# Eight gate units moved behind the last key unit, memory row sums on ScalarE, and five raw buffers in a hybrid attention block

**Profiler page.** One profiled execution on the slowest core, in us unless ns is written; L12 is line 12 of the kernel. 1 busy time (PEld: TensorE's weight loads), 2 busy tenths in 40 slices (PEclk: granted clock), 3 DMA queues, 4 the chain that ended last, 5 costly groups with the idle time before them and its releaser, 6 DMA issues.

```text
span 933.4 us, 8893 instructions; the slowest of 8 cores (924.2 to 933.4 us)
## 1 busy us (share of the span) xinstructions
PE 780.0 (84%) x3422; PEld 615.1 (66%) x3422; DVE 698.6 (75%) x511; ACT 592.2 (63%) x503; POOL 91.9 (10%) x87
## 2 busy tenths in 40 slices
PE   5999998999999985598997898777777777777766
PEld 4777887878888864486785676566565555555544
DVE  3577668677776777987873788877778777778877
ACT  4756564556555678366764587677677667665664
POOL 3340002000000005301120500000000000000000
PEclk9999999999999998799997889999999999899998
DMA  7667885757777778599998689999999999999994
GB/s 189 227 222 280 265 275 205 253 221 234 256 258 244 251 233 304 208 323 330 341 341 303 226 268 334 341 351 325 342 344 345 322 343 343 338 331 341 344 323 180
DMA packets 41514, 268.43 MB, mean 288 GB/s; under 512 B 4864, under 2 KB 5632, under 8 KB 9984
## 3 DMA queue, kind: packets, MB, share of 16 engines
q1 hardware_dynamic: 41184, 267.80, 84.7%
q10 hardware_dynamic: 288, 0.06, 0.0%
HBM read 267.32 MB, written 0.52 MB: 287 GB/s over the span
## 4 chain that ended last, share of the span: by engine, by line
DMA 30%; PE 28%; DVE 18%; ACT 13%; issue 8%; POOL 1%; SPq 1%; ACTq 0%; DVEq 0%; POOLq 0%
DMA raw<-w_stream 17%; DMA late_raw<-w_stream 12%; DVE w_lo L827 10%; ACT w_hi L576 9%; PE light_ps L1207 6%; PE light_ps L1208 5%; PE heavy_ps L1136 3%; PE heavy_ps L1138 3%; PE heavy_ps L1137 3%; DVE late_lo L827 2%; DVE mem_both L1063 2%; PE heavy_ps L1119 1%; DMA raw<-x_t 1%; PE heavy_ps L1121 1%; PE heavy_ps L1120 1%
## 5 line engine op out<-in xcount | busy, mean ns | idle before, releaser
L827 DVE TENSOR_TENSOR w_lo<-raw,w_hi 128x2048 fp32r<-128x2048 f32 (+1 forms) x143 | 312.5, 2194 | 131.2 <-ACT w_hi L576 130.9
L576 ACT ACTIVATE w_hi<-raw 128x2048 fp32r<-128x2048 f32 (+1 forms) x143 | 256.1, 1803 | 142.0 <-PE light_ps L1208 75.0
L827 DVE TENSOR_TENSOR w_lo<-late_raw,w_hi 128x2048 fp32r<-128x2048 f32 (+1 forms) x78 | 157.8, 2045 | 36.6 <-ACT w_hi L576 36.6
L1207 PE MATMUL light_ps<-w_hi,act 128*128 128x512 f32 x312 | 134.3, 431 | 51.9 <-DVE w_lo L827 49.7
L576 ACT ACTIVATE w_hi<-late_raw 128x2048 fp32r<-128x2048 f32 (+1 forms) x78 | 133.1, 1712 | 40.0 <-DMA late_raw<-w_stream 37.0
L1208 PE MATMUL light_ps<-w_lo,act 128*128 128x512 f32 x312 | 128.1, 410 | 0.0
L1207 PEld LDWEIGHTS light_ps<-w_hi,act 128*128 128x128 f32 x312 | 61.6, 197 | 79.5 <-DVE w_lo L827 65.2
L1207 PE MATMUL light_ps<-w_hi,h 128*128 128x512 f32 x192 | 76.1, 396 | 2.6 <-DVE w_lo L827 2.6
L1207 PE MATMUL light_ps<-w_hi,hidden 128*128 128x512 f32 x132 | 57.7, 437 | 23.5 <-DVE w_lo L827 23.4
L1208 PE MATMUL light_ps<-w_lo,h 128*128 128x512 f32 x192 | 75.0, 390 | 0.0
L1208 PEld LDWEIGHTS light_ps<-w_lo,act 128*128 128x128 f32 x312 | 61.9, 198 | 11.6
(11 more groups left out here) (229 smaller groups left out, 1305.6 us busy)
## 6 DMA issues: line engine op xcount, KB each, us to landing
raw<-w_stream SPq DMA_DIRECT2D x150, 1024.0 KB, 8.1
late_raw<-w_stream SPq DMA_DIRECT2D x91, 1024.0 KB, 16.3
raw<-w_stream SPq DMA_DIRECT2D x16, 256.0 KB, 8.2
raw<-x_t SPq DMA_DIRECT2D x3, 1024.0 KB, 6.1
late_raw<-w_stream SPq DMA_DIRECT2D x12, 256.0 KB, 16.3
raw<-mem_t SPq DMA_DIRECT2D x2, 1024.0 KB, 11.0
raw<-x_t SPq DMA_DIRECT2D x4, 256.0 KB, 8.2
x<-x_own SPq DMA_DIRECT2D x1, 512.0 KB, 15.6
```

What stands on the lines that cost most here:

```text
L576: return nc.scalar.activation(dst, src, ACT.Copy, **kw)
L827: return nc.vector.tensor_tensor(dst, a, b, op)
L1207: mm(dst, tokens, hi, start=k == 0, stop=False)
```

**Timings so far.**

- time, median of 3 runs: 934.68 us (934.01 to 981.54)
- span of the profiled execution, slowest core: 933.4 us
- spans of the 8 cores: 924.2 to 933.4 us, granted clock 0.947 to 0.959
- busy: TensorE, VectorE, ScalarE, GpSimd: 780.0, 698.6, 592.2, 91.9 us
- HBM read: 267.32 MB, 287 GB/s over the span
- chain that ended last: DMA 30%, PE 28%, DVE 18%, ACT 13%, issue 8%

**Computes.**

```python
h = rmsnorm(x, norm_mix_g)
q_a, k_a, v_a, q_b, k_b, v_b = split(h @ w_in)              # 1024, 256, 256, 1024, 1024, 1024 columns
q_a, k_a = rope(q_a, positions), rope(k_a, positions)
o_a = swa_sink_attention(q_a, k_a, v_a, sinks)              # chunks of 64, window 128
o_b = stick_breaking_attention(q_b, k_b, v_b)               # 16 heads, strictly causal, all keys
y_a, y_b = o_a @ w_branch_a, o_b @ w_branch_b
gates = sigmoid(h @ w_gate + b_gate)                        # 2 x 2048 columns
x = x + (gates[0] * y_a + gates[1] * y_b) @ w_out
hc, mem_n = rmsnorm(x, norm_cross_g), rmsnorm(mem, norm_mem_g)
x = x + memory_cross_attention(hc, mem_n, w_xq, w_xkv, w_xo)  # 4 heads of 128, 256 memory tokens
hf = rmsnorm(x, norm_ffn_g)
x = x + (silu(hf @ w_gate_half) * (hf @ w_up_half)) @ w_down  # hidden width 5632
return rmsnorm(x, final_norm_g)
```

**Patch.** The light unit behind quarter 1 of each key pair is left out, so eight gate units (the blocks gate 6 and 7) come behind the last key pair. The memory also comes in natural layout, in two extra 1 MB loads ahead of key pairs 1 and 2; ScalarE squares it with a row sum (`accum_out`), and GpSimd's squares, the two matmuls over them and the POOL part of the raw buffer's release are gone. Gate bias is added by VectorE as it empties the PSUM block, and the row scale `rstd` moves into ScalarE's copy of `y`, by a new column `rstd_twice` from one more small matmul. The scratch of 1 KB leaves room for five raw buffers in place of three.

```diff
@@ -76,17 +76,20 @@
 LIGHT = [(b, u) for b in BLOCKS for u in range(UNITS_OF[b[0]])]
 HEAVY = [("v", u) for u in range(8)] + [("k", p) for p in range(PAIRS)]
 FIRST_LIGHT = LIGHT[:UNITS_OF["kv_a"] + 12 * 4]
+AT_KEYS = 1
 STREAM, PE_STEPS = [], []
 light = iter(FIRST_LIGHT)
 for n, heavy in enumerate(HEAVY):
     STREAM.append(heavy)
     for quarter in range(4):
         PE_STEPS.append((heavy, quarter))
-        if n >= UK or quarter == 3:
+        if quarter == 3 or n >= UK and (n < 8 or quarter != AT_KEYS):
             unit = next(light)
             STREAM.append(unit)
             PE_STEPS.append((unit, 0))
-assert next(light, None) is None
+for unit in light:
+    STREAM.append(unit)
+    PE_STEPS.append((unit, 0))
 FIRST_LATE = len(STREAM)
 for (kind, n), u in LIGHT[len(FIRST_LIGHT):]:
     STREAM.append(((kind, n), u))
...
@@ -142,18 +145,21 @@
 X_PARTS, MEM_PARTS = 4, 2
 MEM_AFTER = TURN["k", PAIRS - 1] + 7
 MEM_BEFORE = [RUN_BEFORE[MEM_AFTER] + 1 + 3 * m for m in range(MEM_PARTS)]
+MEM_ROWS_BEFORE = (STREAM.index(("k", 1)), STREAM.index(("k", 2)))
 ARRIVALS = []
 for i, unit in enumerate(STREAM):
     if unit[0] == "v" and unit[1] < X_PARTS:
         ARRIVALS.append(("x_in", unit[1]))
     if i in MEM_BEFORE:
         ARRIVALS.append(("mem_in", MEM_BEFORE.index(i)))
+    if i in MEM_ROWS_BEFORE:
+        ARRIVALS.append(("mem_rows_in", MEM_ROWS_BEFORE.index(i)))
     ARRIVALS.append(("unit", i))
 ARRIVAL_OF = {arrival: n for n, arrival in enumerate(ARRIVALS)}
 
 
 
-RAW_SLOTS = 3
+RAW_SLOTS = 5
 RAW_LATE = [(FIRST_LATE + 6, H_FREE), (FIRST_LATE + 6, H_FREE)]
 RAW_LATE += [(TURN["mem", 7] + 8, end_of("x_q", 0)), (TURN["mem", 7] + 9, TURN["mem", 7])]
 RAW_SLOT, RAW_BEFORE, RAW_USE = [], [], []
...
@@ -202,7 +208,7 @@
 SWA_STAGES = ("q_rope", "swa_scores", "swa_exp", "swa_norm", "swa_turn", "swa_values")
 for name, after in zip(SWA_STAGES, (4, 7, 8, 9, 12, 15)):
     stage(end_of("q_a", 1) + after, name)
-stage(TURN["k", PAIRS - 1] + 4, "gate_sigmoid")
+stage(end_of("gate", 7) + 3, "gate_sigmoid")
 stage(TURN["mem", 1], "mem_stats")
 stage(TURN["mem", 3], "x_kv_out", 0)
 stage(TURN["mem", 3] + 2, "x_k")
...
@@ -215,7 +221,7 @@
 stage(end_of("down", 3), "norm", 2)
 
 
-ONE_BANK = ("turn", "sb_scores", "sb_turn", "sb_values", "norm", "mem_stats", "x_turn", "x_values")
+ONE_BANK = ("turn", "sb_scores", "sb_turn", "sb_values", "norm", "x_turn", "x_values")
 TWO_BANKS = ("stats", "swa_scores", "swa_turn", "swa_values", "x_k", "x_scores")
 BANKS, EMPTIED = {}, {}
 emptied, next_bank = [0, 0], 0
...
@@ -426,6 +434,7 @@
                         sp_.wait_ge(squared, at_ + 1)
                     elif was == "mem_in":
                         sp_.wait_ge(mem_lo, KT // 2 * (at_ + 1))
+                    elif was == "mem_rows_in":
                         sp_.wait_ge(mem_squared, at_ + 1)
                     else:
                         sp_.wait_ge(lo_done, at_ + 1)
...
@@ -448,6 +457,8 @@
                 elif kind == "x_in":
                     sp_.dma_start(dst[:].rearrange("p (k s) -> p k s", k=UK), xT[:, UK * i:UK * (i + 1), :])\
                         .then_inc(raw_in[RAW_SLOT[n]], 16)
+                elif kind == "mem_rows_in":
+                    sp_.dma_start(dst[:], memRows[i, :, :]).then_inc(raw_in[RAW_SLOT[n]], 16)
                 elif kind == "mem_in":
                     half = slice(KT // 2 * i, KT // 2 * (i + 1))
                     sp_.dma_start(dst[:].rearrange("p (k s) -> p k s", k=KT // 2), memT[:, half, :])\
...
@@ -497,27 +508,13 @@
                     link(nc.gpsimd.tensor_tensor(sq[:, 0, :], sq[:, 0, :], sq[:, 1, :], ALU.add))
                     nc.gpsimd.tensor_tensor(sq_sum[:], sq_sum[:], sq[:, 0, :], ALU.add).then_inc(summed, 1)
                 pool.wait_ge(summed, u + 1)
-
-            def mem_part(m):
-
-                n = ARRIVAL_OF["mem_in", m]
-                part = raw[RAW_SLOT[n]][:].rearrange("p (k s) -> p k s", k=KT // 2)
-                squares = kv_x[:].rearrange("p a b -> p (a b)").rearrange("p (k s) -> p k s", k=KT // 2)
-                pool.wait_ge(raw_in[RAW_SLOT[n]], 16 * RAW_USE[n])
-                nc.gpsimd.tensor_tensor(squares, part, part, ALU.mult).then_inc(mem_squared, 1)
-                pool.wait_ge(mem_squared, m + 1)
-                for width in (4, 2, 1):
-                    link(nc.gpsimd.tensor_tensor(squares[:, 0:width, :], squares[:, 0:width, :],
-                                                 squares[:, width:2 * width, :], ALU.add))
-                if m == 0:
-                    link(nc.gpsimd.tensor_copy(mem_sum[:], squares[:, 0, :]))
-                else:
-                    nc.gpsimd.tensor_tensor(mem_sum[:], mem_sum[:], squares[:, 0, :], ALU.add).then_inc(mem_summed, 1)
+            nc.gpsimd.tensor_copy(own_sum.rearrange("p (a t) -> p a t", a=2), over_tiles(sq_sum[:, 0:T], 2))\
+                .then_inc(sum_twice, 1)
 
             def add_squares(kind, n):
 
                 if kind == "x_out" and n == 0:
-                    pool.wait_ge(stat_done, 3)
+                    pool.wait_ge(stat_done, 2)
                 tiles_ = slice(NB * n, NB * (n + 1))
                 link(nc.gpsimd.tensor_tensor(sq_own[:], x[:, tiles_, :], x[:, tiles_, :], ALU.mult))
                 link(nc.gpsimd.tensor_tensor(sq_own[:, 0:2, :], sq_own[:, 0:2, :], sq_own[:, 2:4, :], ALU.add))
...
@@ -531,9 +528,6 @@
                     nc.gpsimd.tensor_copy(sq_sums[:, 0, :], sq_sums[:, 1, :]).then_inc(red_ready, 1)
 
             for turn in range(UNITS):
-                if turn == MEM_AFTER:
-                    for m in range(MEM_PARTS):
-                        mem_part(m)
                 for name, i in STAGES[turn]:
                     if name == "swa_scores":
 
...
@@ -548,11 +542,7 @@
                         continue
                     kind, n = BLOCKS[i]
                     tiles_ = slice(NB * n, NB * n + NB)
-                    if kind == "gate":
-                        drained_by(pool, "turn", i)
-                        nc.gpsimd.tensor_tensor(gates[:, tiles_, :], gates[:, tiles_, :],
-                                                over_tokens(B_GATE + NB * n, NB), ALU.add).then_inc(biased, 1)
-                    elif kind in ("out", "x_out", "down"):
+                    if kind in ("out", "x_out", "down"):
 
                         drained_by(pool, "turn", i)
 
...
@@ -595,6 +585,7 @@
                     ac.wait_ge(stat_done, 1)
                     ac.wait_ge(const_ready, 4)
                     sqrt(rstd[:], after_ps[:, 0, :]).then_inc(drained[0], 1)
+                    sqrt(rstd_twice[:], after_ps[:, 1, 2 * TT:2 * TT + 2])
                     sqrt(rstd_col[:].rearrange("p a b -> p (a b)"), after_ps[:, 1, 0:2 * TT]).then_inc(drained[1], 1)
                     nc.scalar.preload_act_table_set("natural_log_exp_and_others")
                 elif name == "v_out":
...
@@ -654,19 +645,19 @@
                     last.then_inc(o_hi, 1)
                 elif name == "gate_sigmoid":
                     nc.scalar.preload_act_table_set("sigmoid_and_others")
-                    ac.wait_ge(biased, 8)
+                    drained_by(ac, "turn", NUMBER["gate", 6])
+                    drained_by(ac, "turn", NUMBER["gate", 7])
                     nc.scalar.activation(gates[:], gates[:], ACT.Sigmoid).then_inc(gates_ready, 1)
                 elif name == "mem_stats":
                     nc.scalar.preload_act_table_set("sqrt_and_others")
-                    ac.wait_ge(stat_done, 2)
-                    sqrt(mem_rstd[:].rearrange("p a b -> p (a b)"), bank_of("mem_stats")[:, 0:4])\
-                        .then_inc(drained[BANKS["mem_stats", 0][0]], 1)
+                    ac.wait_ge(mem_squared, MEM_PARTS)
+                    sqrt(mem_rstd[:], mem_sum[:]).then_inc(mem_rooted, 1)
                 elif name == "split":
                     kind, part = BLOCKS[n]
                     split_high(SPLIT_OF[kind] + part)
                 elif name == "norm":
 
-                    ac.wait_ge(stat_done, 3 + n)
+                    ac.wait_ge(stat_done, 2 + n)
                     dst = (rstd_rows[0], rstd_rows[1], rstd_own)[n]
                     sqrt(dst[:], bank_of("norm", n)[:, 0:dst.shape[1]]).then_inc(drained[BANKS["norm", n][0]], 1)
                     if n < 2:
...
@@ -674,7 +665,7 @@
                 elif name == "x_kv_out":
                     ac.wait_ge(rstd_ready, 2)
                     ac.wait_ge(unit_done, TURN["mem", UK * n + 3] + 1)
-                    copy(kv_x[:, 0, BW * n:BW * (n + 1)], heavy_ps[:, 2 * n, :], scale=mem_rstd[:, 0, 0:1])\
+                    copy(kv_x[:, 0, BW * n:BW * (n + 1)], heavy_ps[:, 2 * n, :], scale=mem_rstd[:, 0:1])\
                         .then_inc(kv_act, 1)
                 elif name == "x_k":
 
...
@@ -712,6 +703,9 @@
                     after = 0 if kind == "x_q" else 1
                     ac.wait_ge(rows_ready, after + 1)
```

(53 more changed lines are left out.)

**Effect.** The edit saved 1.0% of the run time.

The changed kernel takes 924.64 us (924.41 to 926.18), a ratio of 0.9895 to the kernel before, 95% interval [0.9866, 0.9923]: 1.05% faster, 9.8 us of 934.7. Ratios are always against runs of the kernel before on the same chip; there it took 934.68 us beside the changed kernel, 931.76 beside the first four experiments and 964.88, on another chip, beside the two with half loads, so the ratios are compared and not the times. A gain given in us is the difference of two ratios times 934.68 us. The span of the profiled execution is 922.7 us, on core 0.

What follows compares the result with a forecast made beforehand. TensorE was taken to bound the kernel up to about 340 us, DMA after it. 934.7 + 9.8 - 12 - 6 - 6 - 2 = 918.5 us, called 917 us for spared low clock, range 903 to 931.

Steps and rivals of the forecast that it cites:

- closing the hole is worth 12 us: At 370 to 390 us, with GpSimd out and five buffers, nearly all 12 us of DMA idle time comes back.
- two buffers are worth 14 us: 6 us from 2 MB held after the early stage, 6 us at 510 to 520 us, 2 us at start and TensorE gap.
- the gate move costs 9.8 us: Eight units leave the stage hiding their loads for the one waiting on loads: 8 x (3.07 - 1.84) = 9.8 us more.
- 1.5 us from the clock: Filled gaps spare some low clock, 0.65 to 0.66 in the hole at 370 to 390 us: 918.5 becomes 917 us.
- The limit of the late stage: Behind the early stage, after about 340 us, DMA is the limit, at a share of 1.00 and 342 GB/s.
- The rival: Memory conversion still stalls loads, extra buffers only fill and stop, the gate move's 9.8 us stay: 944 us; no separate chance.

Runs made afterwards that it cites:

- the first four experiments: Changed kernel without gate move, 0.9783; with three raw buffers, 1.0107; with gate move and extra buffers undone, 0.9919; kernel before with five raw buffers, 0.9877.

**Why the time fell by 9.8 us and not by the 17.7 that were forecast.**

**Main cause.** The change holds two gains and one loss. With the memory row sums, the bias and the row scale moved, and nothing else, the kernel was 7.6 us faster (ratio 0.9919); with two more raw buffers on top, a further 12.7 us (0.9783, which is 911.32 us); moving eight gate units, weight blocks of 1 MB that the core multiplies with its own tokens, behind the last key pair gave 10.5 us back (0.9895). 7.6 + 12.7 - 10.5 = 9.8 us, where the forecast had 12 + 14 + 1.5 - 9.8 = 17.7. Each of the three measured parts is known to about 3 us either way. The kernel with all of the change but the gate move is the fastest of those run that compute the layer.

**Step: closing the hole is worth 12 us.** This is the step that failed most: 7.6 us alone, 8.8 beside five buffers, which is 4.4 or 3.2 us of the 7.9 us by which the sum was off. The hole lay at 370 to 390 us, behind the last key pair (the keys of all tokens), and its cause was read rightly. Before, GpSimd squared the memory while VectorE made its low parts; single operations of 128x256 took up to 3.87 us instead of 0.47, eight of them 13.98 us, and TensorE stood still for 14.51 us. After it, eight take 3.25 us. The Trainium skill ("SBUF — State Buffer", section "SBUF: two separate sides") says that VectorE with two SBUF inputs and a GpSimd operation that reads SBUF exclude each other for a whole instruction; this trace agrees: GpSimd's squares took 3.60 us each on the same core, and the held-up VectorE operation up to 3.87.

What the forecast had wrong is the price. It took DMA's idle time, 12 us, as what would come back, as if the stretch waited for loads. With five buffers and the hole still open it did not: between the last key pair and the first unit of the output projection ScalarE, which takes up each load first, waited 0.0 us for loads (cores 0 to 3; 12.2 before), and TensorE still stood still for 10.6 us. With the memory part changed as well, on the same chip, VectorE's busy time in that stretch fell from 75.4 to 64.3 us and the stretch from 84.0 to 74.6 us. So 9.4 us came back, in step with the 11.1 us less of VectorE's busy time, while the loads had nothing left to give. And the two extra loads of memory rows, called free, were not with three buffers: the key pairs took 172.5 us in place of 170.3 (eight cores' mean), and ScalarE waited 10.5 us for loads within them in place of 2.6 (cores 0 to 3). With five buffers they took 170.2 us and it waited 0.0 us.

**Step: two buffers are worth 14 us.** Near enough: 11.5 us alone, 12.7 beside the memory part. The two places were right too: with the buffers alone DMA's idle time fell by 4.8 us behind the key pairs (327 to 347 us) and by 7.3 us at 500 to 560 us (mean of cores 0 to 3), where 6 and 6 were forecast. Beside the gate move they are worth 19.8 us. With three buffers ScalarE then waited 10.2 us for loads in the key pairs and 17.6 us behind them, and with five 0.0 and 10.7 us (cores 0 to 3). Without the two buffers the rest of the change is 1.07% slower than the kernel before.

**Step: the gate move costs 9.8 us, because its units join the stage that waits for loads.** The price held, 10.5 us; the reason is at most a part of it. The waits did appear: from the last key pair to the first unit of the output projection ScalarE waited 9.8 us for loads with the eight gate units there, and 0.0 us without them (eight cores' mean). But with weight loads of half the size it waited 0.0 us either way, and the move still cost 8.4 us (about 3 us either way). The forecast compared a load's 3.07 us with TensorE's 1.84 us for a unit. In the mean of the eight cores, with full loads (the kernel before took 934.7 us beside the run with the move and 931.8 beside the one without), the key pairs became 16.1 us shorter (170.2 to 154.1, 2.0 us a unit) and the stretch behind them 27.0 us longer (74.8 to 101.9, 3.4 us a unit). With half loads that stretch still became 23.7 us longer (77.2 to 100.9, 3.0 us a unit). A unit adds only 2.3 us of VectorE's time there (82.76 - 64.57 = 18.2 us for eight), so even without any wait for loads it costs more than the busiest engine's own work. The units leave a stage in which TensorE is 98 to 99% busy, by core 4 (the forecast said 99 to 100%; its own windows have 98.7 and 96.1%), for one in which none is: VectorE 82 to 86%, TensorE 80 to 83%, ScalarE 75 to 77%. That the price came out so well is partly luck: both sides of the subtraction were too low by like amounts.

How much of the 10.5 us the loads account for stays open. The half-load runs were made on another chip, where the kernel before took 964.88 us; there the stretch without the gate units took 77.2 us against 74.8, with no wait for loads in either, so that a few us saved by half loads can be hidden in the 101 us. What fills the time above VectorE's own was not isolated; in-order waits of the three engines for each other are argued, not shown.

**Step: 1.5 us from the clock.** Not found in the mean over the span, 0.942 to 0.958 after and 0.947 to 0.959 before. The hole's low clock, 0.65 to 0.66, is gone, and from the last key pair to the first output unit the granted clock rose from 0.86 to 0.91 (eight cores' mean); but the clock is 0.69 at 320 to 330 us, among the gate units, after.

**The limit of the late stage** was read rightly: on the slowest core of both kernels DMA runs at a share of 0.99 to 1.00 and 331 to 346 GB/s from 550 to 900 us. The Trainium skill ("DMA: Bandwidth & Descriptors", section "Specifications") puts the limit of one core at about 358 GB/s of HBM traffic; the trace agrees, 3 to 8% below.

**The rival** (944 us, buffers that only fill and stop) is excluded by the kernel with five buffers alone: 11.5 us faster.

**What to carry to other kernels.**

Before pricing the removal of a hole, ask which engine is busy all through it: what comes back is the time that this engine loses, not the idle time of the others. Before moving work out of a stage that one engine bounds, read from the busy rows and the waits what the stage that takes it is short of; a load rate that fits the price can be a coincidence. A run with half loads helps to tell, if it is compared on the same chip with the same kernel at full loads, which was not done here. And take a bundled change apart: here one of three parts cost as much as the whole gained.

**What the runs showed beyond that.**

Two raw buffers are worth 11.5, 12.7 or 19.8 us, depending on what else stalls. Halving nearly all weight loads (270 to 147 MB) brought only 6.7%: the ratio to the kernel before went from 0.9895 to 0.9231, and without the gate move from 0.9783 to 0.9139, 6.6%. Between 600 and 800 us VectorE was then busy for 90 to 91 of 100 us on core 2, so the late stage has two limits close together.
